# Two landing buffers for the weights in place of three, the context loaded first, two modulation blocks inside the MLP

### What is the reference?

```python
# first block, MLP part and gate
h   = rmsnorm(x, g_pre_mlp)
x   = x + rmsnorm(relu(h @ w_up) ** 2 @ w_down, g_post_mlp)   # 1024 -> 4096 -> 1024
x   = x + rmsnorm(sigmoid(x @ w_ple_gate + b_ple_gate) * (p @ w_ple_proj), g_post_ple)

# second block, per layer
shift_l, scale_l, gate_l = split(silu(c)     @ w_mod + b_mod, 3)   # w_mod: 1024 x 3072
shift_c, scale_c, gate_c = split(silu(c_ctx) @ w_mod + b_mod, 3)
u_lat = rmsnorm(h_lat, norm) * (1 + scale_l) + shift_l
u_ctx = rmsnorm(h_ctx, norm) * (1 + scale_c) + shift_c             # h_ctx starts as ctx, 256 x 1024
```

### Which lines change?

The third landing buffer goes away. The context is loaded near the start and the squares of its two tiles are summed at the start of the MLP. Modulation block 1 is loaded, multiplied and copied between the up and the down chunks of MLP step 1, block 2 in step 3.

```diff
@@ _chunks: the load order
     for c in range(8):
         fm(f"up{c}", "w_up", c * 512, c * 512 + 512)
-        if c == 0:
-            mods(1, 2)
+        if c in (1, 3):
+            mods((c + 1) // 2, 1)
@@ _use_order
-    ahead = {1: "up0.0", 2: "up0.0", 3: "ple", ...
+    ahead = {1: "down0.0", 2: "down2.0", 3: "ple", ...
@@ _landings
-        if i < len(CHUNKS) and (k < 2 or i < FIRST_BLOCK):
+        if i < len(CHUNKS):
...
-    for k in range(3):
+    for k in range(2):
         put(k, None)
@@ Kit
-        self.landing = [self.wraw[:, 0, :], self.wraw[:, 1, :], self.H[:, 0:2, :].rearrange("p a b -> p (a b)")]
+        self.landing = [self.wraw[:, 0, :], self.wraw[:, 1, :]]
...
-        self.mod_ring, self.up_ring = Ring(2, 6, 3, 6, 3, 6, 3, 6, 3, 6, 3, 6), Ring(4, 5, 6, 7)
+        self.mod_ring, self.up_ring = Ring(2, 3, 6, 3, 6, 3, 6, 3, 6, 3), Ring(4, 5, 6, 7)
@@ te_first_mix
-    for m in (0, 1, 2):
-        te_mods(K, m)
+    te_mods(K, 0)
     te_norm_turn(K, "mlp", 2, D)
@@ te_mlp, between up and down of step c
+        if c in (1, 3):
+            te_mods(K, (c + 1) // 2, K.up_ring)
@@ ac_first_mix
     a.activation(K.csilu[:, :, 0:2], ..., ACT.Silu).then_inc(K.sem("csilu"), 1)
+    a.dma_start(K.H[:, 0:2, :], K.ins["ctx"].rearrange("(t p) d -> p t d", p=P)).then_inc(K.sem("ctx_in"), 16)
...
     ac_squares(K, "post_mix", ...)
+    ac_mods(K, 0)
     ac_squares(K, "mlp", lat, D, ...)
@@ ac_mlp
+    ac_squares(K, "um0", [K.H[:, i, :] for i in range(2)], D, [[(K.sem("ctx_in"), 16)], []])
     for c in range(9):
...
+        if c in (1, 3):
+            ac_mods(K, (c + 1) // 2)
@@ ac_latents
-    a.wait_ge(K.sem("weights_lo"), SPLIT_NO["pg1.1"] + 1)
-    a.dma_start(K.H[:, 0:2, :], K.ins["ctx"].rearrange("(t p) d -> p t d", p=P)).then_inc(K.sem("ctx_in"), 16)
     tiles = [K.H[:, i, :] for i in range(4)]
-    ac_squares(K, "um0", tiles, D, ...)
+    ac_squares(K, "um0", tiles[2:], D, ..., first=2)
@@ the VectorE program of the first mix
     ve_residual(K, "post_mix", K.rowbuf[:, 0, :], "g_post_mix")
+    ve_mods(K, 0)
     ve_norm_turn(K, "mlp", 2, "g_pre_mlp", K.uT, 2)
-    for m in range(3):
-        ve_mods(K, m)
@@ ve_mlp
+        if c in (1, 3):
+            ve_mods(K, (c + 1) // 2)
@@ po_first_block
-    for m in range(3):
-        po_mods(K, m)
+    po_mods(K, 0)
     for n in range(16):
...
+        if n in (4, 8):
+            po_mods(K, n // 4)
```

More of the change, by code:

```diff
@@ L155 @@
 SPLIT_NO = {name: p for p, name in enumerate(SPLIT)}
-FIRST_BLOCK = NUMBER["pg1.1"] + 1
 def _use_order():
-    ahead = {1: "up0.0", 2: "up0.0", 3: "ple", 5: "mq.1", 6: "mk.1", 7: "mv.1", 8: "mo.1", 9: "z00.1", 10: "z01.1", 11: "out00.1"}
+    ahead = {1: "down0.0", 2: "down2.0", 3: "ple", 5: "mq.1", 6: "mk.1", 7: "mv.1", 8: "mo.1", 9: "z00.1", 10: "z01.1", 11: "out00.1"}
     out = []
@@ L329, in __init__ @@
         self.g_count, self.squares = Count(self.sem("pool_steps")), Count(self.sem("squares"))
-        self.slot_in = [self.sem(f"weights_in_slot{k}") for k in range(3)]
-        total, self.slot_value = [0] * 3, {}
+        self.slot_in = [self.sem(f"weights_in_slot{k}") for k in range(2)]
+        total, self.slot_value = [0] * 2, {}
         for name in LOAD_ORDER:
@@ L569, in te_norm_turn, with te_mods @@
         K.xn_freed[at] = te_turn(K, (name, i), K.xn[:, i % 2, 0:width], width, ready, pair)
-def te_mods(K, m):
+def te_mods(K, m, ring=None):
     t = K.t
-    u = te_bank(K, K.mod_ring.next(), ("mod", m))
+    u = te_bank(K, (ring or K.mod_ring).next(), ("mod", m))
     for kc in range(2):
@@ L1048, in ac_mods, with ac_squares @@
         ac_after(K, f"mod{m}.{k}")
-def ac_squares(K, name, srcs, width, ready, junk=None):
+def ac_squares(K, name, srcs, width, ready, junk=None, first=0):
     a, ss = K.a, K.ss[name][0]
     j = K.probs[:, 0:2, :].rearrange("p a b -> p (a b)") if junk is None else junk
-    for i, src in enumerate(srcs):
-        for mark in ready[i]:
+    for i, src in enumerate(srcs, first):
+        for mark in ready[i - first]:
             a.wait_ge(*mark)
@@ L1254, in ac_latents @@
     a = K.a
-    a.wait_ge(K.sem("weights_lo"), SPLIT_NO["pg1.1"] + 1)
-    a.dma_start(K.H[:, 0:2, :], K.ins["ctx"].rearrange("(t p) d -> p t d", p=P)).then_inc(K.sem("ctx_in"), 16)
     tiles = [K.H[:, i, :] for i in range(4)]
-    ac_squares(K, "um0", tiles, D, [[(K.sem("ctx_in"), 16)], [], [(K.sem("residual_added_pool"), 3)], [(K.sem("residual_added"), 3)]])
+    ac_squares(K, "um0", tiles[2:], D, [[(K.sem("residual_added_pool"), 3)], [(K.sem("residual_added"), 3)]], first=2)
     ac_norm_turn(K, "um0", tiles, D, K.uT, [i * P for i in range(4)], [K.freed["pg1.1"]], modulated=True)
```

### What did one profiled run look like?

How to read it: one execution, slowest core, us unless ns; L and a number is a source line. 1 busy time by engine, 2 the same in 40 slices (tenths; PEclk the granted TensorE clock), 3 DMA queues, 4 the chain that set the end, 5 groups by cost and what they waited for, 6 DMA issues and landing times.

```text
span 1212.5 us, 14755 instructions
## 1 busy us (share of the span) xinstructions
PE 1011.7 (83%) x6042; PEld 820.4 (68%) x6042; DVE 552.1 (46%) x855; ACT 433.3 (36%) x695; POOL 205.8 (17%) x244
## 2 busy tenths in 40 slices
PE   3998758999996839787999976799696897898976
PEld 3886648989985629446787733678484767676865
DVE  3656433444544561125545645433525233564643
ACT  4445333434443363225422033122316226222442
POOL 3500022101101140210010100022224000740001
PEclk8999878999998859998999877899797898999998
DMA  8732154656557122123025220045343131123040
GB/s 295 225 117 84 46 200 161 199 178 198 184 182 227 54 75 70 40 70 104 1 76 187 92 82 1 1 140 173 105 132 93 60 100 55 36 74 133 1 138 35
DMA packets 83782, 134.09 MB, mean 111 GB/s; under 512 B 4841, under 2 KB 42651, under 8 KB 83460
## 3 DMA queue, kind: packets, MB, share of 16 engines
q1 hardware_dynamic: 79520, 120.54, 30.4%
q0 software_dynamic: 3184, 8.08, 2.1%
q10 hardware_dynamic: 1012, 4.53, 1.1%
HBM read 132.04 MB, written 1.10 MB: 110 GB/s over the span
## 4 chain that ended last, share of the span: by engine, by line
PE 67%; DVE 9%; ACT 9%; DMA 8%; issue 4%; POOL 3%; ACTq 0%; POOLq 0%; DVEq 0%
PE banks L503 30%; PE banks L644 8%; PE banks L742 8%; PE banks L761 7%; PE banks L631 4%; ACT w_hi L1036 4%; PE banks L612 3%; DVE w_lo L1461 3%; DMA wraw<-in_l_w_in 3%; PE banks L619 2%; DMA wraw<-in_l_w_mod 2%; PE banks L584 1%; POOL arena L2234 1%; DMA wraw<-in_l_w_out 1%; ACT probs L1060 1%
## 5 line engine op out<-in xcount | busy, mean ns | idle before, releaser
L1461 DVE TENSOR_TENSOR w_lo<-wraw,w_hi 128x2048 fp32r<-128x2048 f32 (+3 forms) x73 | 167.8, 2300 | 272.5 <-ACT w_hi L1036 272.5
L1036 ACT CAST w_hi<-wraw 128x2048 fp32r<-128x2048 f32 (+3 forms) x73 | 135.6, 1859 | 263.1 <-PE banks L503 98.8
L503 PE MATMUL banks<-w_hi,uT_hi 128*128 128x512 f32 (+2 forms) x464 | 184.4, 397 | 8.8 <-DVE w_lo L1461 5.8
L503 PE MATMUL banks<-w_lo,uT_hi 128*128 128x512 f32 (+2 forms) x464 | 181.0, 390 | 0.0
L503 PE MATMUL banks<-w_hi,uT_lo 128*128 128x512 f32 (+2 forms) x464 | 180.7, 389 | 0.0
L503 PEld LDWEIGHTS banks<-w_hi,uT_hi 128*128 128x128 f32 x464 | 90.7, 195 | 27.8 <-issue 11.6
L503 PE MATMUL banks<-uT_hi,w_hi 128*128 128x256 f32 (+1 forms) x264 | 93.7, 355 | 18.0 <-DVE arena L1965 7.0
L503 PEld LDWEIGHTS banks<-w_hi,uT_lo 128*128 128x128 f32 x464 | 90.2, 194 | 17.1
L503 PEld LDWEIGHTS banks<-w_lo,uT_hi 128*128 128x128 f32 x464 | 90.6, 195 | 15.8
L503 PE MATMUL banks<-uT_lo,w_hi 128*128 128x256 f32 (+1 forms) x264 | 89.8, 340 | 0.0
L503 PE MATMUL banks<-uT_hi,w_lo 128*128 128x256 f32 (+1 forms) x264 | 89.7, 340 | 0.0
(11 more groups left out here) (245 smaller groups left out, 1852.4 us busy)
## 6 DMA issues: line engine op xcount, KB each, us to landing
wraw<-in_l_w_in SPq DMA_DIRECT2D x26, 1024.0 KB, 5.1
wraw<-in_l_w_mod SPq DMA_DIRECT2D x21, 1024.0 KB, 5.2
wraw<-in_w_up SPq DMA_DIRECT2D x11, 1024.0 KB, 5.3
wraw<-in_w_down SPq DMA_DIRECT2D x11, 1024.0 KB, 5.1
wraw<-in_l_w_out SPq DMA_DIRECT2D x8, 1024.0 KB, 5.2
wraw<-in_w_in SPq DMA_DIRECT2D x6, 1024.0 KB, 7.7
H<-in_w_up SPq DMA_DIRECT2D x5, 1024.0 KB, 5.3
H<-in_w_down SPq DMA_DIRECT2D x5, 1024.0 KB, 5.0
```

The source lines that it names most:

```text
L503: m = t.matmul(u.ps[:, 0:n], l[x], r[y], start=(kc + k + j == 0), stop=(kc == kparts - 1 and k == kn - 1 and j == 2))
L1036: a.copy(K.halves(name)[0], K.raw(name)).then_inc(K.sem("weights_hi"), 1)
L1461: v.tensor_tensor(lo, K.raw(name), hi.bitcast(F32), ALU.subtract).then_inc(K.sem("weights_lo"), 1)
```

### How long did it take before?

| what | before |
|---|---|
| time, median of 3 runs | 1213.62 us (1212.23 to 1216.53) |
| the profiled execution's own time | 1213.77 us |
| its span in the profile | 1212.5 us |
| TensorE (matmul) busy | 1011.7 us, 83% |
| VectorE busy | 552.1 us, 46% |
| ScalarE busy | 433.3 us, 36% |
| GpSimd busy | 205.8 us, 17% |
| chain that ended last: PE, DVE, ACT, DMA, issue | 67%, 9%, 9%, 8%, 4% |
| mean granted TensorE clock | 0.902 of full speed |
| load of a `w_in` chunk of the first block, to landing | 7.7 us, median |
| load of a `w_up` / `w_down` chunk, to landing | 5.3 / 5.1 us, median |

### What did the forecast say?

The prediction took TensorE to set the MLP's pace, until loads and splits in series make it wait. It added 37 (moved blocks), 2 (clock), 7.5 (block 3) and 4 us (start) to 1213.6: 1264 us, range 1247 to 1278.

### Faster or slower?

Change in run time: +4.8%.

The changed kernel took 1272.03 us (median of 4 runs, 1270.42 to 1273.13) beside 1215.07 us for the kernel before on the same chip: a ratio of 1.0478, 95% interval 1.0459 to 1.0497. It is about 57 us slower. The profiled execution spans 1269.1 us, against 1212.5 us.

A forecast was written before the change was run, and what follows sets the result against it.

The forecast's parts named there:

- the start: Kernel start: third weight chunk loads after the first split, beside context and bias, at 7.7 us per load; 4 us added.
- The moved blocks: MLP steps 1 and 3: three loads and splits in series, 9.5 us each; about 18.6 us a block, 37 for two.
- The clock: MLP, after TensorE's idle time: matmuls at a low clock, some 2 us more for the two moved blocks.
- Block 3: After the MLP: modulation block 3's second half waits until the first is used; one more load in series, 7.5 us with product.
- The context's return: Context's 4.90 us load off the path after the MLP: gives back 0, since the last residual add ends later.
- Ahead of the MLP: Before the MLP: two blocks less are multiplied, but up0.0 and up0.1 now load in series; 0 in sum.

### Why was the prediction right?

It forecast 1264 us and a slower kernel; 1272.03 us were measured, 57 us more than before, where 50 were forecast. The mechanism was right, and one term was mis-sized: the start, 4 us forecast and 10.5 us measured. By stages the spans grew by 10.5 us at the start, 39.5 us in the MLP, 9.1 us behind it and 0.2 us in the rest, less 2.7 us ahead of the MLP, where the prediction had 4, 39, 7.5, 0 and 0. That the total missed by only some 6 us is in part luck, as 2.7 us came back that were not foreseen.

**The main cause** is a series in the load order. A modulation block occupies both landing buffers unsplit until TensorE has multiplied it, and then the same buffer takes three chunks one after the other. Each is loaded, rounded by ScalarE and has its remainder taken by VectorE before the next load may start. In the changed kernel this took from 223.72 to 253.35 us, 29.6 us where TensorE had 10.91 us of down chunks to multiply, and twice so; the MLP lasts 221.4 us in place of 181.9. With the next two chunks sent to both buffers, and nothing else altered, the kernel took 1256.56 us, 15.5 us less: that much is the order's alone. The MLP then lasts 207.4 us; the one round that is left stands there because a block takes both buffers and no chunk can be loaded behind it.

**The moved blocks.** The prediction took one round of 9.5 us from the second block, where two buffers were in use already, and three rounds from the load order: 18.6 us a block and 2 us for the clock, 39 in all. Measured are 18.7 and 18.5 us for the two blocks, 1.7 and 1.6 us for their slow up pairs, 40.5 us in all. The clock's part is 3.3 us where 2 were forecast. The MLP as a whole is only 39.5 us longer, since its first four up chunks took 24.50 us in place of 25.51. That this loss is in the MLP does not mean that the move is answerable for all of it: with the blocks put back ahead of the MLP the kernel took 1249.51 us, 22.5 us less and not 39.5, since two buffers make them wait in series there too and the MLP starts 18.8 us later. By parts, and from the ratios, the missing third buffer alone costs 26.6 us (1238.83 us with the blocks ahead of the MLP and the context late), the early context 8.6 us on top, and the moved blocks 22.8 us on top of both, each uncertain by 2 to 4 us.

**The clock.** Behind the idle time the up pair takes 13.20 us in place of 11.51, with a mean granted clock of 0.87 where it was 1.00; over 228 to 254 us, the waits included, the mean is 0.79. A mean between 0.5 and 1.0 says that part of the stretch was at 1.2 GHz and the rest at 2.4. The Trainium skill, TensorE: Matmul & The Clock Gate, section What's actually happening, says that the gate passes half of the pulses of a 2.4 GHz clock when the engine has not been busy. By that page the slow matmuls follow the wait and are no cause of their own; the trace agrees, as the clock was 1.00 in the same 26 us of the kernel before.

**Block 3.** The prediction had one more load in series and its product, 6.41 + 1.05 = 7.5 us. It was 7.30 + 1.94, and the stage grew by 9.1 us. The 1.05 us was taken from a modulation block in the second transformer block, where TensorE ran at the full clock; behind the waits here the product ran at a granted clock of 0.50, as the one half on the path (1.94 us) had in the kernel before.

**The start** is the term that was mis-sized: 4 us were put there for the third weight chunk having no buffer of its own, and 10.5 us were measured. The prediction named the context and the bias beside this load, but priced it at the usual 7.7 us. With the context alone loaded at its old place the kernel took 1263.60 us and attention started 1.0 us later than before: the missing buffer by itself costs 1 us there, and the context's early 1 MB, on top of it, 9.5 us. Beside the context the third chunk took 11.90 us to land, against about 9.4 us without it; its remainder then fell into GpSimd's second pass over the bias, took 7.89 us in place of 2.29 and ended 8.2 us later (44.72 against 36.51 us). Its 72 matmuls, for which TensorE had stood idle since about 37 us, took 10.51 us at a mean granted clock of 0.82. The prediction costed a transfer by its length and did not ask what would run beside the split that it delayed.

**The context's return** was forecast as 0. In the kernel before, the chain from the last rounding of the gate's weights to the scaling of the first tile is 13.80 us, the 4.90 us load among it (first the kernel before, then the changed one):

```profile
426.42 1.46 ACT w_hi L1036
...
429.07 4.90 DMA H<-in_ctx
...
440.22 1.16 ACT xn L1069
```

```profile
483.02 1.46 ACT w_hi L1036
...
489.25 3.32 POOL H L2075
...
496.40 1.16 ACT xn L1069
```

After the change the same stretch is 13.38 us, with the residual add in the load's place. A wait of 4.90 us on the chain was worth 0.4 us: the residual add ran beside it and was the next wait in line. With the context loaded in a quiet place after attention, the kernel took as long as with the context late (ratios 1.0406 and 1.0408, a difference uncertain by some 4 us).

**Ahead of the MLP** the prediction had 0, two blocks less to multiply against the first two up chunks that "now" load in series; 2.7 us were given back from attention's start to the MLP's. The step was misread: these two chunks share one buffer in the kernel before as well, where the second load follows the first one's remainder at 159.53 us. What is new is that the first of them waits for block 0's buffer. Counted from attention's start it is issued 11.3 us later (at 170.22 us of the span in place of 148.36), and from its issue to the MLP's start 14.1 us less pass, with two blocks less between them.

Left open: of the 11.90 us some 2.5 are the context's, as the load took about 9.4 us without it; how much of the rest is the bias's is not shown, since no kernel ran without the bias beside it. Nor did a kernel load the context early with three buffers, as the third buffer is the context's place.

### What carries over to other kernels?

Before work is put between two streamed stages, follow which buffer each next chunk gets: a program that assigns buffers in the order of use can send three chunks in a row to the one that was freed first, and then each round of load and split is paid in full. An operand that is used unsplit from its landing buffer takes the prefetch away for the chunks behind it, and the loss moves along with it. A load moved to the start of a kernel is not free because it is early; what it delays there may be a chain with no slack.

### What did the runs show of the hardware?

A VectorE subtraction of two SBUF tensors that comes up while GpSimd's pass over two SBUF tensors is running is stopped until the pass ends, and then takes nearly its full time. In the changed kernel the pass ends at 35.87 + 6.69 = 42.56 us and the remainder at 36.83 + 7.89 = 44.72, 2.16 us later, for an operation that takes 2.29 us alone (spans on GpSimd are rough). In the kernel before, the remainder of the fourth chunk, from the chain, and the pass, from the timeline, are

```profile
38.22 6.12 DVE w_lo L1461
```

```profile
35.04 7.15 POOL L2107 TENSOR_TENSOR arena<-probsT,arena 128x3072 f32<-128x3072 f32 x1
```

with ends at 44.34 and 42.19, 2.15 us apart; with the context late they are at 45.36 and 43.22, 2.14 us. The Trainium skill, SBUF — State Buffer, section SBUF: two separate sides, calls the port pair of the two engines "an **exclusive lock**, not a bandwidth split". The three pairs agree. The same section of the Trainium skill gives the lock to whichever starts first, and this is seen too: with the context late the third chunk's remainder ran from 34.22 to 36.51, the record of the pass begins at 35.17, and the pass took 8.05 us in place of 6.69, ending 6.71 us behind the remainder. That is how 2.5 us of load became 8.2 us: the remainder that had held up the pass now came behind its start and was held up by it.

In one point the trace differs from this section of the Trainium skill, which lets such a subtraction contend with any GpSimd operation that reads SBUF. GpSimd's first pass over the bias reads one SBUF tensor; with the context late its row is

```profile
27.23 7.96 POOL L2109 TENSOR_SCALAR arena<-arena 128x3072 f32<-128x3072 f32 x1 [8.97 <-DMA arena<-in_bias_t]
```

and it ends at 35.19, but the remainder that began at 34.22 took its 2.29 us all the same. The measurement decides for this pair; in the kernel before, a remainder that began at 32.45 within the same pass took 3.02 us, which no run explains.
